# Both products of a convolution module computed from split weights and inputs, with the norm's root applied when a tile is read

## The chip, the cores and the metric

One core of a Trainium2 chip runs the whole program in one launch. The metric is device time in microseconds (us). All data are float32. The core's engines work from their own queues and wait on semaphores: PE (TensorE, matrix products into PSUM), DVE (VectorE), ACT (ScalarE), POOL (GpSimd) and SP, which issues most DMAs.

## The reference

One step of a two-layer trunk for 512 prompt tokens and 8 x 8 sample tokens (T = 576 columns), D = 1024, F = 2816 after rounding. Layer 0 mixes with RWKV-7, layer 1 with a causal convolution module; each layer then has a gated feed-forward part with a depthwise convolution of width 3:

```python
x = x + rms(mixer(rms(x, g0)), g1);  x = x + rms(conv_ffn(rms(x, g2)), g3)

# layer 1's mixer
h = x @ w_in + b_in                      # 1024 -> 2048
h = h[..., :C] * sigmoid(h[..., C:])     # the gate ("glu")
h, new_buf = causal_dwconv(h, buf, dw_w, dw_b)   # width 31
h = silu(layernorm(h, ln_w, ln_b))
return h @ w_out + b_out                 # 1024 -> 1024

# feed-forward
h, new_buf = causal_dwconv(x @ w_in, buf, dw_w, dw_b)   # width 3
g, u = split(h);  return (silu(g) * u) @ w_out
```

The outputs are the trunk's result and the new states of every layer.

## The kernel before

Channels lie on partitions: every activation is eight blocks (kt) of 128 x 576. A product's output tile is 128 channels x 576 tokens, in two halves of 288 columns and two PSUM banks; four such tiles fit. Tiles are numbered through the program (`TILES`, `TB`): `begin(t)` lets PE start tile t when tile t - 4 has been read (`tile_read`), and a finished tile raises `tile_full`.

There are two kinds of products. `gemm` (with `product`, L523) multiplies float32 by float32, 16 calls a tile, each of which the trace shows as two matmuls. `parts` (L870), used in both feed-forward parts, multiplies split operands: a weight block is rounded to fp32r by ACT (`w_hi`, L1272), POOL subtracts that from the block to get its low part (`w_lo`, L1961), activations are split by ACT (`high`, L1062) and DVE (L1445), and each product is the sum of high x high, high x low and low x high, 48 matmuls for eight blocks. The split activations are not normalised: the root of the RMS norm multiplies each tile when DVE reads it from PSUM.

The order in the second half of the program: feed-forward 0 (`ffn(0)`), its norm n3 and the residual (`postnorm`), norm n4 (`norm`, `prenorm`: squares by ACT, sums by PE, root by ACT, reciprocal and eight scalings by DVE), then the convolution module, norm n5, residual, norm n6, `ffn(1)`, and the end, which turns the result back to token rows.

In the module, `gemm("glu")` makes 16 tiles in pairs (value, gate). ACT reads both tiles of a pair into `gsig` (bias, sigmoid; L1348, L1350), DVE multiplies them into `gb` (L1841, L1843). The convolution of width 31 is divided: for blocks 4 to 7 PE multiplies with diagonals (`tap_tiles`, L995, `join`, L1004; the diagonals are written by POOL, L2065), for blocks 0 to 3 DVE makes 31 taps each (L1902). DVE also makes the sample tokens' convolution for all eight blocks (`decode_rows` L1869, `decode_sum` L1874, `decode_bias` L1879). DVE's order is written out by a loop: after every `GLU_EVERY` = 15 taps it takes the next pair from ACT, with the decode steps put between the taps that follow; two blocks' taps alternate. When all is done DVE gathers the newest rows (`newest`, L1852). PE turns them (`go`), then sums for the layernorm (`ln`), ACT and DVE normalise, ACT applies silu (L1384), and `gemm("co")` makes eight tiles.

A feed-forward part runs through `FSTEPS`: up steps (in loops of four tiles: gate and value of two hidden blocks) and down steps (eight tiles over 4 or 6 hidden blocks). In the up loop ACT issues two `w_hi`, silu, the hidden block's high part, and that again; POOL issues per tile one `w_lo` and then the copies of old and new rows (`tails`, L1969; L2008). Weights of the feed-forward parts pass through two ring slots and four split slots. Down tiles of 4 or 6 blocks are split at the full size of 8 blocks.

At the end SP stores 88 pieces of the new feed-forward state, and PE turns the output to token rows by float32 products with diagonals that hold the last gain (`y_rows`, L950), sums the last norm (L965) and DVE adds the residual (L1935).

Of the kernel before, what the change touches and what calls it, by code (L numbers as in the profile page):

```python
# [29 lines left out]
P = 128  # L30
# [75 lines left out]
for _name, _rows in PARAMS:  # L106
# [17 lines left out]
SQ_NORMS = ["n1", "n2", "n3", "n5", "n6", "n7"]  # L124
# [9 lines left out]
         ("f0", NFFN - 4), ("fo0", 2), ("d0", 4), ("n3", 1),  # L134
         ("gst", 4), ("n4", 1), ("glu", 2 * KT), ("dw", 2 * len(DW_PE)), ("go", 2), ("ln", 2), ("co", KT), ("n5", 1), ("fst1", 2), ("n6", 1),
# [10 lines left out]
XT_BEFORE = {4: (0,), 5: (1,), 6: (2, 3), 7: (4,)}  # L146

# [38 lines left out]
A_GB = REG  # L186
A_GR = A_GB + KT * GB
A_CO = A_GR + NGS
A_SIG = A_CO + REG
GLU_EVERY = 15  # L190
A_DIAG = A_SIG + 2 * T
A_MOVED = A_DIAG + len(DW_PE) * CW * 32
assert A_MOVED + 6 * SEQ <= A_FR
# [6 lines left out]
def build(nc, a, out):  # L200
    with ExitStack() as ctx:
# [42 lines left out]
        grows = arena[:, 4 * REG:4 * REG + NGG * P].rearrange("p (g n) -> p g n", n=P)  # L244
# [7 lines left out]
        gsig = region(A_SIG, 2)  # L252
# [40 lines left out]
        gain_diag = arena[:, A_H + 5 * D:A_H + 6 * D].rearrange("p (k n) -> p k n", n=P)  # L293
# [5 lines left out]
        def gain(n, kt):  # L299
# [8 lines left out]
                 "diag_ready", "ln_v", "gain_ready", "y_done", "dec_scaled", "vm_ready"]  # L308
# [11 lines left out]
                                           "h_hi", "h_lo", "hid32_ready", "hid_hi", "hid_lo")} for l in range(2)]  # L320
        block = ctx.enter_context(nc.Block())
# [32 lines left out]
        def _(eng):  # L354
# [76 lines left out]
            def ffn(l):  # L431
# [8 lines left out]
                eng.wait_ge(sm["tile_full"], TB[("wo", "co")[l]] + KT - 2)  # L440
# [24 lines left out]
            eng.wait_ge(sm["tile_full"], TB["d0"] + 1)  # L465
# [5 lines left out]
            weights("glu", a["conv_w_in"][0], [n // 2 + KT * (n % 2) for n in range(2 * KT)])  # L471

            def ffn_state(l):
                eng.wait_ge(sm["tile_read"], TB[f"fo{l}"] + 2)
                for g in range(7):
                    m = min(7, 2 * FT - 7 * g)
                    for q in range(m):
                        f = 7 * g + q
                        store(out["p_ffn"][l, 0, :, f * P:(f + 1) * P], ost[18 * q:18 * q + 2, g * P:(g + 1) * P])
                        store(out["s_ffn"][l, :, :, f * P:(f + 1) * P].rearrange("b w n -> (b w) n"), ost[18 * q + 2:18 * q + 18, g * P:(g + 1) * P])  # L480
# [3 lines left out]
            weights("co", a["conv_w_out"][0], range(RING))  # L484
# [8 lines left out]
            weights("co", a["conv_w_out"][0], range(KT), first=RING)  # L493
# [14 lines left out]
        def _(pe):  # L508
# [42 lines left out]
            def gemm(name, src, pre, first=0):  # L551

                for j in range(first, KT if name not in ("glu",) else 2 * KT):
# [328 lines left out]
            def ffn(l):  # L882
# [58 lines left out]
                if l == 0:  # L941
                    product(TB["n3"], sum_terms("n3"))

            def y_rows(g, ns):
# [3 lines left out]
                for n in ns:  # L948
                    pe.wait_ge(sm["tile_read"], down_tile(1, NFFN - KT, n) + 1)
                    ins = pe.matmul(ps[0:k, s + P * n:s + P * n + P], mb[:, n, g * P:g * P + k], gain_diag[:, n, :], start=True, stop=True)  # L950
                return ins

            def y_tiles():

                pe.wait_ge(sm["gain_ready"], 1)
                for g in range(3):
                    begin(TB["yt"] + g)
                    y_rows(g, range(KT - 1))
                t = TB["n7"]
# [7 lines left out]
                for g in range(5):  # L967
                    if g == 3:
# [3 lines left out]
                    y_rows(g, range(KT - 1, KT) if g < 3 else range(KT)).then_inc(sm["tile_full"], 1)  # L972

            ffn(0)
            pe.wait_ge(sm["gst_in"], 48)
            for t in range(4):
                transposes(TB["gst"] + t, [grows[:, g, :] for g in range(4 * t, min(4 * t + 4, NGG))])
            norm_sums("n4")
            gemm("glu", h, (sm["h_ready"], 0))
# [43 lines left out]
            gemm("co", cvo, (sm["z_ready"], 0))  # L1023
# [7 lines left out]
        def _(act):  # L1031
# [25 lines left out]
            def root(name):  # L1057
                take(TB[name])
                freed(f(two(tmp[:, 2, :]), wide(TB[name]), ACT.Sqrt, bias=con[:, C_EPS:C_EPS + 1]))  # L1059
# [207 lines left out]
            def w_hi(l, at, i=None):  # L1267
# [830 lines left out]
```

## Time and profile before

| | us |
|---|---|
| median of 3 runs | 1952.18 (1948.68 to 1953.13) |
| the profiled execution | 1949.16 |
| its span, first to last instruction | 1947.3 |
| PE busy | 1817.1 (93%) |
| DVE busy | 1147.7 (59%) |
| POOL busy | 568.2 (29%) |
| ACT busy | 522.9 (27%) |

The span is one execution on the chip. Busy time is a mean over stages with different limits, so a stage is read by itself. L-numbers are lines of the kernel. In a timeline a row is: start, duration, engine, line, operation, out<-in, count, and in brackets what ended an idle time before it.

### The profile page before, as it was taken

To read this page: it belongs to the slowest core of one execution; us is meant where nothing else is said; L and a number is where in the kernel's file an instruction comes from. 1 tells how busy PE (TensorE), PEld (TensorE's weight loads), DVE (VectorE), ACT (ScalarE), POOL (GpSimd) and SP (SyncE) were. 2 spreads that over 40 slices of the span, in tenths; PEclk is the share of its full clock that TensorE was granted. 3 is DMA by queue.
4 is the path that set the end of the run, shared out by engine and by line. 5 is a ranking of instruction groups with operands and counts; after the bars stand their busy time and mean duration, and the time that the engine had idled before them with its cause. 6 is when DMAs were issued, how large, how long until landed. Compare 5 with 4: busy or idle time off the path is not lost.

```text
span 1947.3 us, 43492 instructions
## 1 busy us (share of the span) xinstructions
PE 1817.1 (93%) x18515; PEld 1622.0 (83%) x18515; DVE 1147.7 (59%) x1913; ACT 522.9 (27%) x868; POOL 568.2 (29%) x512
## 2 busy tenths in 40 slices
PE   6999998999999979899999996999897979999998
PEld 5767768898886769899999994775576979999998
DVE  6148314655545047858385646999307868758384
ACT  2136211222223133222222232001424232222222
POOL 0000000211213044464545441000024455554543
PEclk8999989999998989899999998999898999999999
DMA  5212200000001421132322240211121223232322
GB/s 158 76 33 60 63 0 3 14 15 15 4 14 46 100 65 46 53 109 65 100 80 82 79 112 11 75 51 49 31 69 33 75 62 102 65 104 68 101 60 74
DMA packets 228801, 117.76 MB, mean 60 GB/s; under 512 B 26321, under 2 KB 226473, under 8 KB 228489
## 3 DMA queue, kind: packets, MB, share of 16 engines
q1 hardware_dynamic: 228035, 115.05, 20.9%
q8 instruction: 134, 2.20, 0.5%
q10 hardware_dynamic: 598, 0.24, 0.1%
q14 instruction: 34, 0.28, 0.0%
HBM read 109.31 MB, written 6.67 MB: 60 GB/s over the span
## 4 chain that ended last, share of the span: by engine, by line
PE 81%; DVE 12%; issue 4%; ACT 1%; DMA 1%; DVEq 1%; SPq 0%; POOL 0%; ACTq 0%
PE ps L870 37%; PE ps L523 26%; PE ps L659 12%; PE ps L600 2%; PE ps L995 2%; DVE tmp L1410 1%; DVE arena L1438 1%; DVE arena L1622 1%; DVE arena L1810 1%; DVE arena L1624 1%; DVE x L1442 1%; DVE arena L1814 1%; PE ps L534 1%; DVE arena L1628 1%; PE ps L1004 1%
## 5 line engine op out<-in xcount | busy, mean ns | idle before, releaser
L870 PE MATMUL ps<-hsplit,wsplit 128*128 128x288 f32 x4224 | 572.8, 298 | 26.7 <-DVE hsplit L1445 25.9
L870 PEld LDWEIGHTS ps<-hsplit,wsplit 128*128 128x128 f32 x4224 | 569.0, 190 | 29.4 <-issue 19.7
L523 PE MATMUL ps<-arena 128*128 128x288 f32 (+1 forms) x1728 | 428.4, 411 | 14.5 <-ACT arena L1384 6.5
L1961 POOL TENSOR_TENSOR wsplit<-arena,wsplit 128x1024 fp32r<-128x1024 f32 x152 | 366.9, 2417 | 244.3 <-ACT wsplit L1272 244.1
L523 PEld LDWEIGHTS ps<-arena 128*128 128x128 f32 (+1 forms) x1728 | 328.1, 191 | 114.2 <-issue 17.2
L870 PE MATMUL ps<-hidsplit,wsplit 128*128 128x288 f32 x2112 | 294.9, 302 | 23.9 <-POOL wsplit L1961 20.0
L870 PEld LDWEIGHTS ps<-hidsplit,wsplit 128*128 128x128 f32 x2112 | 291.2, 194 | 25.9 <-issue 16.5
L659 PE MATMUL ps<-arena 64*64 64x64 f32 (+2 forms) x7008 | 267.1, 229 | 22.5 <-DVE arena L1622 13.1
L659 PEld LDWEIGHTS ps<-arena 64*64 64x64 f32 x7008 | 238.7, 137 | 42.8 <-DVE arena L1622 18.2
L1272 ACT ACTIVATE wsplit<-arena 128x1024 fp32r<-128x1024 f32 x152 | 158.6, 1055 | 268.2 <-PE ps L870 169.2
L1809 DVE TENSOR_SCALAR arena<-arena,par 128x512 f32<-128x512 f32 x88 | 157.4, 1789 | 16.2 <-DVE arena L1795 15.6
L1949 POOL TENSOR_TENSOR tmp<-tmp 128x576 f32<-128x576 f32 x36 | 56.5, 1569 | 349.7 <-ACT tmp L1055 349.3
L1813 DVE SCALAR_TENSOR_TENSOR arena<-arena,par 128x512 f32<-128x512 f32 x176 | 132.3, 752 | 23.1 <-DVE arena L1814 5.8
L1410 DVE RECIPROCAL tmp<-tmp 128x576 f32<-128x576 f32 x7 | 26.3, 3753 | 154.7 <-ACT tmp L1059 143.7
L1778 DVE TENSOR_TENSOR arena<-arena,ps 128x576 f32<-128x576 f32 x48 | 35.8, 752 | 126.8 <-PE ps L870 126.8
L2022 POOL TENSOR_TENSOR hg<-arena 128x512 f32<-128x512 f32 x9 | 11.6, 1289 | 298.2 <-ACT hg L1169 298.2
L1330 ACT ACTIVATE hidsplit<-arena 128x576 f32 (+1 forms) x44 | 30.2, 686 | 244.3 <-DVE arena L1819 244.3
L2008 POOL COPY arena<-arena 128x16 f32 (+1 forms) x80 | 32.7, 409 | 185.9 <-DVE arena L1814 185.5
L1902 DVE SCALAR_TENSOR_TENSOR arena<-arena,par 128x512 f32<-128x512 f32 x120 | 83.6, 748 | 1.1
L2027 POOL TENSOR_TENSOR tmp<-tmp,hg 128x512 f32<-128x512 f32 x9 | 11.4, 1267 | 219.8 <-ACT tmp L1181 219.8
L1814 DVE SCALAR_TENSOR_TENSOR arena<-arena,par 128x64 f32<-128x64 f32 x176 | 64.0, 364 | 0.0
L1596 DVE TENSOR_TENSOR arena<-ps,con 128x256 f32<-128x256 f32 x18 | 7.6, 424 | 95.3 <-PE ps L659 95.3
(214 smaller groups left out, 1666.6 us busy)
## 6 DMA issues: line engine op xcount, KB each, us to landing
arena<-ffn_w_in SPq DMA_DIRECT2D x88, 512.0 KB, 3.9
arena<-ffn_w_out SPq DMA_DIRECT2D x48, 384.0 KB, 3.5
arena<-conv_w_in SPq DMA_DIRECT2D x16, 512.0 KB, 4.1
arena<-rwkv_wk SPq DMA_DIRECT2D x8, 512.0 KB, 7.5
arena<-rwkv_wr SPq DMA_DIRECT2D x8, 512.0 KB, 4.2
arena<-rwkv_wv SPq DMA_DIRECT2D x8, 512.0 KB, 4.3
arena<-rwkv_wo SPq DMA_DIRECT2D x8, 512.0 KB, 4.4
arena<-ffn_w_out SPq DMA_DIRECT2D x16, 256.0 KB, 2.7
```

Of the source, the lines that this page charges most:

```text
L523: ins = pe.matmul(ps[0:m, o:o + HALF], lhs, rhs[:, HALF * z:HALF * z + HALF], start=st, stop=sp)
L600: ins = pe.matmul(ps[m, o:o + HALF], lhs, rhs[:, HALF * z:HALF * z + HALF], start=start, stop=stop)
L659: ins = pe.matmul(o[e:e + HS], lhs[e:e + HS], rhs[e:e + HS], start=start, stop=stop)
L870: ins = pe.matmul(ps[:, s + 512 * z:s + 512 * z + HALF], lhs(u, i), rhs[:, v, j, HALF * z:HALF * z + HALF], start=i == 0 and n == 0, stop= ...
L1272: f(wsplit[:, at % 4, 0], ring[:, at % 2], ACT.Copy).then_inc(FF[l]["w_hi"], 1)
L1410: seq(v.reciprocal(tmp[:, 2, :], tmp[:, 2, :]))
L1809: v.tensor_scalar(cv[:, j, 0:SEQ], rp[:, 0:SEQ], tap(0), bias, ALU.mult, ALU.add).then_inc(chain, 1)
L1813: v.scalar_tensor_tensor(cv[:, j, 0:SEQ], rp[:, n:n + SEQ], tap(n), cv[:, j, 0:SEQ], ALU.mult, ALU.add).then_inc(chain, 1)
L1814: ins = v.scalar_tensor_tensor(cd, rd[:, :, n:n + DS], tap(n), cd, ALU.mult, ALU.add)
L1902: ins = v.scalar_tensor_tensor(dst, src, w, dst, ALU.mult, ALU.add)
L1949: p.tensor_tensor(tmp[:, 3, :], tmp[:, 0, :] if kt == 1 else tmp[:, 3, :], tmp[:, kt % 2, :], ALU.add).then_inc(sm["acc_add"], 1)
L1961: p.tensor_tensor(wsplit[:, at % 4, 1], ring[:, at % 2], wsplit[:, at % 4, 0].bitcast(F32), ALU.subtract)\
```

## The change

Both products of the module are made from split operands. `conv_product` takes the place of `gemm("glu")` and `gemm("co")`: three tiles side by side while the input's blocks arrive, then one after the other. The 24 weight tiles are split like those of the feed-forward parts, in program order on ACT (`conv_w_hi`) and POOL (`conv_w_lo`).

- n4: the residual's `postnorm` makes the split of x with gain 4; the sums of squares go over POOL as in the other norms; the reciprocal root goes into `rs4`. The eight scalings are gone.
- Reading a pair of glu tiles: DVE multiplies each tile by `rs4` from PSUM (two instructions), ACT applies the sigmoid in SBUF, DVE multiplies with the bias. `GLU_EVERY` is 5.
- The layernorm's output is split: ACT copies the high part after each silu, DVE subtracts.
- The turn of the old convolution rows (`gst`) goes ahead of n3's sums, and DVE, not ACT, reads them.
- Feed-forward: ACT's and POOL's order in the up loop is another; weights of down tiles are split at their own size (4 or 6 blocks).
- End: ACT scales the outputs (`scaled`), PE turns them with plain transposes; half of the last state's stores are issued by ACT.

```diff
+            conv_product("glu", GLU_W, 2 * KT, CV["h_lo"], "n4")      # was norm_sums("n4"); gemm("glu", h, ...)
+            conv_product("co", CO_W, KT, CV["z_lo"])                  # was gemm("co", cvo, ...)
...
+            def conv_product(name, first, count, ready, norm=None):
+                t0 = TB[name]
+                begin(t0 + LOOK - 1)
+                pe.wait_ge(CV["w_lo"], first + LOOK)
+                for kt in range(KT):
+                    if norm and kt == KT - 1:
+                        product(TB[norm], sum_terms(norm))
+                    pe.wait_ge(ready, kt + 1)
+                    for j in range(LOOK):
+                        ins = parts(t0 + j, weight(j), hsplit, kt, KT)
...
+                for j in range(LOOK, count):
+                    begin(t0 + j)
+                    pe.wait_ge(CV["w_lo"], first + j + 1)
+                    split_product(t0 + j, weight(j % 4), hsplit, KT)
...
             for n in range(KT):      # ACT, glu
+                for j in (2 * n + 4, 2 * n + 5):
+                    conv_w_hi(GLU_W + j)
+                act.wait_ge(sm["tile_read"], TB["glu"] + 2 * n + 2)
+                f(gsig[:, 0, :], gsig[:, 0, :], ACT.Sigmoid, bias=pcol("conv_b_in", KT + n))
...
             def glu(kt):             # DVE
+                dve.wait_ge(sm["tile_full"], ta + 1)
+                v.tensor_tensor(two(gsig[:, 1, :]), wide(ta), two(rs4), ALU.mult)
+                dve.wait_ge(sm["tile_full"], tb + 1)
+                v.tensor_tensor(two(gsig[:, 0, :]), wide(tb), two(rs4), ALU.mult)
+            def gate_rows(kt):
+                dve.wait_ge(sm["sig_ready"], kt + 1)
+                seq(v.scalar_tensor_tensor(gb[:, kt, NSTATE:NSTATE + SEQ], gsig[:, 1, 0:SEQ], b, gsig[:, 0, 0:SEQ], ALU.add, ALU.mult))
...
-                    late = [decode_sum, decode_bias]
+                    late = [gate_rows, decode_rows, decode_sum, decode_bias]
-                while len(active) < 2 and waiting and waiting[0][0] < done_glu:
+                while len(active) < 2 and waiting and waiting[0][0] < done_glu - bool(late):
...
+            for j in range(4, CO_W + 4):     # POOL, while the glu tiles are made
+                conv_w_lo(GLU_W + j)
+                if j - 4 < len(DW_PE):
+                    p.tensor_tensor(diag[:, m], ...)
...
+                    def iteration(i, n_hi):  # ACT, up loop
+                        w_hi(l, at + AHEAD, i, n_hi)
+                        w_hi(l, at + 1 + AHEAD, i, n_hi)
+                        gate(i, 0)
+                        w_hi(l, at + 2 + AHEAD, i, n_hi)
+                        hid_high(i, 0)
+                        w_hi(l, at + 3 + AHEAD, i, n_hi)
+                        gate(i, 1)
+                        hid_high(i, 1)
...
+                    def iteration(i, n_lo):  # POOL, up loop
+                        w_lo(at + AHEAD, i, n_lo)
+                        for j in range(1, 4):
+                            w_lo(at + j + AHEAD, i, n_lo)
+                            history(i, j - 1)
+                        history(i, 3)
...
-                    ins = pe.matmul(ps[0:k, s + P * n:s + P * n + P], mb[:, n, g * P:g * P + k], gain_diag[:, n, :], start=True, stop=True)
+                    ins = pe.transpose(ps[0:k, s + P * n:s + P * n + P], scaled_out[n][:, g * P:g * P + k], ident)
```

## Rows read from the trace of the kernel before

**Rows 1.** Windows: length, busy of PE, PEld, DVE, ACT, POOL, clock, DMA, GB/s.

```profile
1182.00:1188.00 6.00, 6.00 (x13) 4.28 (x14) 6.00 (x9) 2.05 (x3) 0.00 (x0) 0.50 0.01 3
...
1199.00:1325.00 126.00, 126.00 (x528) 98.29 (x544) 114.12 (x140) 12.60 (x17) 0.00 (x0) 0.99 0.19 54
...
1372.00:1399.00 27.00, 18.35 (x68) 12.77 (x66) 10.59 (x12) 11.60 (x18) 0.00 (x0) 0.89 0.07 15
1399.00:1466.00 67.00, 66.60 (x269) 51.84 (x269) 4.08 (x11) 20.32 (x29) 13.14 (x8) 0.97 0.25 74
```

**Rows 2.** The chain in order of time: start, time, engine, written tensor, line, matmuls.

```profile
1148.30 19.20 PE ps L870 x144
...
1171.09 3.77 DVE tmp L1410
...
1198.95 125.83 PE ps L523 x512
...
1372.62 8.01 PE ps L523 x32
...
1399.40 66.29 PE ps L523 x264
```

**Rows 3.** DVE's timeline in the glu stage.

```profile
1204.08 2.24 DVE L1837 COPY arena<-arena 128x240 f32<-128x240 f32 x8
1216.94 0.69 DVE L1841 TENSOR_TENSOR arena<-arena 128x512 f32<-128x512 f32 x1 [10.62 <-ACT arena L1350]
...
1217.93 3.78 DVE L1869 TENSOR_TENSOR tmp<-arena,par 128x1984 f32<-128x1984 f32 x1
1221.74 2.22 DVE L1874 TENSOR_REDUCE arena<-tmp 128x64 f32<-128x1984 f32 x1
...
1344.97 13.88 DVE L1902 SCALAR_TENSOR_TENSOR arena<-arena,par 128x512 f32<-128x512 f32 x18
```

**Rows 4.** Timeline of DVE and POOL in an up loop.

```profile
1129.30 0.75 DVE L1813 SCALAR_TENSOR_TENSOR arena<-arena,par 128x512 f32<-128x512 f32 x1 [0.15 <-DVE arena L1810]
1129.51 2.79 POOL L1961 TENSOR_TENSOR wsplit<-arena,wsplit 128x1024 fp32r<-128x1024 f32 x1 [0.42 <-ACT wsplit L1272]
...
1129.97 2.42 DVE L1814 SCALAR_TENSOR_TENSOR arena<-arena,par 128x64 f32<-128x64 f32 x1
...
1133.20 0.28 DVE L1814 SCALAR_TENSOR_TENSOR arena<-arena,par 128x64 f32<-128x64 f32 x1
```

**Rows 5.** Timeline of DVE and of POOL in another up loop.

```profile
1653.75 0.45 DVE L1793 TENSOR_TENSOR arena<-ps,tmp 128x288 f32<-128x288 f32 x1
...
1653.92 2.39 POOL L1961 TENSOR_TENSOR wsplit<-arena,wsplit 128x1024 fp32r<-128x1024 f32 x1 [1.78 <-ACT wsplit L1272]
```

**Rows 6.** Groups by line: busy, mean ns, idle before and its releasers.

```profile
L1961 POOL TENSOR_TENSOR wsplit<-arena,wsplit 128x1024 fp32r<-128x1024 f32 x152 | 366.9, 2417 | 244.3 <-ACT wsplit L1272 244.1
...
L870 PE MATMUL ps<-hidsplit,wsplit 128*128 128x288 f32 x2112 | 294.9, 302 | 23.9 <-POOL wsplit L1961 20.0 <-issue 3.9
...
L1778 DVE TENSOR_TENSOR arena<-arena,ps 128x576 f32<-128x576 f32 x48 | 35.8, 752 | 126.8 <-PE ps L870 126.8
...
L2065 POOL TENSOR_TENSOR arena<-con,par 128x992 f32<-128x992 f32 x4 | 8.5, 2163 | 6.3 <-PE ps L534 6.3
...
L1350 ACT ACTIVATE arena<-ps,par 128x576 f32<-128x576 f32 x8 | 5.9, 742 | 46.7 <-PE ps L523 46.7
```

**Rows 7.** DVE's timeline: the reciprocals of norms n5 and n6.

```profile
1466.49 3.75 DVE L1410 RECIPROCAL tmp<-tmp 128x576 f32<-128x576 f32 x1 [63.41 <-ACT tmp L1059]
...
1502.79 3.75 DVE L1410 RECIPROCAL tmp<-tmp 128x576 f32<-128x576 f32 x1 [6.23 <-ACT tmp L1059]
```

**Rows 8.** Timeline of ACT and of PE around feed-forward 0's first down step.

```profile
827.20 0.68 ACT L1330 ACTIVATE hidsplit<-arena 128x576 f32 x1 [5.85 <-DVE arena L1819]
...
831.41 15.33 PE L870 MATMUL ps<-hidsplit,wsplit 128*128 128x288 f32 x96 [4.41 <-POOL wsplit L1961]
```

**Rows 9.** ACT's timeline at the end of the program.

```profile
1936.98 0.26 ACT L1390 ACTIVATE tmp<-ps,con 128x4 f32<-128x4 f32 x1 [5.22 <-PE ps L965]
```

More of the change, by code:

```diff
@@ L146, with blocks @@
 XT_BEFORE = {4: (0,), 5: (1,), 6: (2, 3), 7: (4,)}
+def blocks(t):
+    at = 0
+    for kind, m0, m1 in FSTEPS:
+        n = 4 * (m1 - m0) if kind == "up" else KT
+        if t < at + n:
+            return KT if kind == "up" else m1
+        at += n
 def down_tile(l, at, n):
@@ L470, in _, with split_weights @@
             eng.wait_ge(FF[0]["hist_ready"], 2 * FT)
-            weights("glu", a["conv_w_in"][0], [n // 2 + KT * (n % 2) for n in range(2 * KT)])
+            def split_weights(first, src, order):
+                for j, n in enumerate(order):
+                    if first + j >= RING:
+                        eng.wait_ge(CV["w_lo"], first + j - RING + 1)
+                    wtile(WB["glu"] + first + j, src, n)
+            split_weights(GLU_W, a["conv_w_in"][0], [n // 2 + KT * (n % 2) for n in range(2 * KT)])
             def ffn_state(l):
@@ L482, in _ @@
             ffn_state(0)
-            weights("co", a["conv_w_out"][0], range(RING))
+            split_weights(CO_W, a["conv_w_out"][0], range(KT))
             eng.wait_ge(sm["tile_read"], TB["go"] + 2)
@@ L551, in gemm @@
             def gemm(name, src, pre, first=0):
-                for j in range(first, KT if name not in ("glu",) else 2 * KT):
+                for j in range(first, KT):
                     w = WB[name] + j
@@ L941, in ffn @@
                 if l == 0:
+                    pe.wait_ge(sm["gst_in"], 48)
+                    for t in range(4):
+                        transposes(TB["gst"] + t, [grows[:, g, :] for g in range(4 * t, min(4 * t + 4, NGG))])
                     product(TB["n3"], sum_terms("n3"))
@@ L1313, in ffn @@
                             if at + n + AHEAD < NFFN:
-                                w_hi(l, at + n + AHEAD)
+                                w_hi(l, at + n + AHEAD, nf=blocks(at + n + AHEAD))
                             if m0 + m1 == FT:
@@ L1406, in after, with norm_scale @@
                     dve.wait_ge(sm["vec_done"], done[0])
-            def norm_scale(name, first=0):
+            def norm_scale(name, first=0, dst=None):
                 dve.wait_ge(sm["tile_read"], TB[name] + first + 1)
-                seq(v.reciprocal(tmp[:, 2, :], tmp[:, 2, :]))
+                seq(v.reciprocal(tmp[:, 2, :] if dst is None else dst, tmp[:, 2, :]))
                 after()
-            def prenorm(name, n, ready=None):
-                norm_scale(name)
-                if ready:
-                    dve.wait_ge(sm["tile_read"], ready)
-                for kt in range(KT):
-                    v.scalar_tensor_tensor(h[:, kt, :], x[:, kt, :], gain(n, kt), tmp[:, 2, :], ALU.mult, ALU.mult)\
-                        .then_inc(sm["h_ready"], 1)
             xs = [0]
             def postnorm(name, n, split=None):
-                if split is not None:
+                w = CV
+                if split is not None and split[1] is not None:
                     w = FF[split[1]]
@@ L1447, in postnorm @@
                 xs[0] += KT
-                if split is not None:
+                if split is not None and split[1] is not None:
                     norm_scale(("n2", "n6")[split[1]])
```

228 lines of the change are left out of this document (148 added, 80 removed).

## The prediction

> **What bounds the kernel now.** I read the windows by stage first. While the 16 glu tiles are made, PE is busy for all of 126 us, and DVE for 114 of the same 126 [rows 1]: the stage belongs to PE, but DVE has almost nothing left to give. The chain of waits in order of time then gives the price of either kind of product. A glu tile costs 32 of the float32 matmuls, 512 of which take 125.83, so 0.246 each and 7.86 a tile; 144 matmuls of split parts take 19.20, so 0.133 each, and 48 of them make a tile in 6.40 [rows 2]. DVE's timeline in that stage shows what it does for each pair, and that it runs without a break from 1216.94 to 1344.97 + 13.88 = 1358.85 [rows 3]. PE starts the layernorm's sums at 1372.62 [rows 2], so DVE has 13.8 to spare there, and no more. Last come the rows in which DVE and POOL work at once [rows 4, 5].
>
> **Glu, on PE.** 16 tiles fall from 125.8 to 102.4, and the first three start while the residual is still being added. Taken alone that is 23 us and more. But a tile can start only when the tile four before it has been read, and the reader is now DVE, in an order in which each pair's reads stand behind the former pair's decode steps and five taps.
>
> **Glu, on DVE.** Its work between the first gate row and the last tap is now 1358.85 - 1216.94 = 141.9 [rows 3]. Added are 16 reads from PSUM by a product with one SBUF operand, 0.75 each (the nearest row has the same shape and sources [rows 6]), 12.0 in all; and eight waits for ACT's sigmoid, which now stands between two steps of DVE: 0.74 [rows 6] and two handovers of 0.03, 6.4 in all. ACT's own reads go, but ACT was idle there.
>
> When does DVE begin? The residual after n3 now has the shape of the one after n5, with split and squares: from the start of n5's reciprocal at 1466.49 to the end of n6's at 1502.79 + 3.75 is 40.05 [rows 7]. n3's reciprocal started at 1171.09 [rows 2]; four PSUM reads by DVE (0.67 each by columns, 2.7 together) now precede it, most of it inside the wait for the last square: I take 1.1, between 0 and 2.7. So n4's reciprocal ends at 1212.2, the eight state copies and a memset take 2.24 [rows 3] and about 0.3, and the first pair is read at 1214.8. Without anything else the last tap would end at 1214.8 + 141.9 + 12.0 + 6.4 = 1375.1.
>
> **The port that DVE and POOL share.** In this stage POOL did nothing before [rows 1]. Now it makes 16 low parts and four diagonals there. In rows 4 POOL's low part is held 0.4 beyond its usual 2.4 until DVE's L1813 ends, and then DVE's next instruction L1814, which is 0.28 when alone, takes 2.42 and ends as POOL's does: with two operands in SBUF, each waits for the other, and a waiting POOL gets in ahead of DVE's queue. A DVE instruction that reads PSUM and one SBUF operand is not held: 0.45 as POOL starts [rows 5]. The taps have the form of L1813 and L1814. POOL's time is 16 x 2.42 + 4 x 2.16 = 47.3 [rows 6]. The first two low parts and diagonals (9.2) fall on n4's reciprocal and the first sigmoid. Of the rest I let 3 fall on the reads and the reduction, which has one operand: ACT issues both high parts of a pair right after the sigmoid, so POOL starts as DVE goes into gate, tap and the decode product. That leaves 35, between 25 (a third of it in the free 1.5 + 0.8 + 2.2 of a pair's cycle) and 43.
>
> A pair's cycle on DVE is then 1.5 reads, 0.8 sigmoid, 1.0 gate, 3.8 and 2.2 for decoding, 0.2 bias, about 3.6 for five taps, 13.1 in all, plus 4.8 for two low parts: 17.9 against PE's 12.8. DVE is the bound; when the eighth pair is read, 89 of 124 taps are left, some 62 us, against PE's tap tiles that took 1324.78 to 1372.62. The last tap ends at 1375.1 + 35 = 1410.1. PE has the turning of the gathered rows ahead of the sums, so DVE's gather (short copies, 2.2 with PE's turn, by the eight in rows 3) is on the path too: the sums start at 1412.3 in place of 1372.62, **39.7 later**.
>
> PE will then have waited some 30 us. After the wait ahead of 1182, 13 matmuls took 6.0, 0.46 each, at a granted clock of 0.50, the 1.2 GHz level [rows 1], where the layernorm's 32 took 8.01 [rows 2]. I take 6 us at that level, so **3 more**; between 0 and 7 (all 32 at it).
>
> The Trainium skill's page "SBUF — State Buffer", section "Who interferes with whom", goes one step beyond these rows: there a plain copy between SBUF places can run in a two-port mode that holds the shared pair too. No run here shows it for the eight state copies, as POOL was idle beside them.
>
> **Layernorm and the out product.** Eight tiles go from 8 x 7.86 = 62.9 to 51.2, 11.7 less. But the first block starts later: DVE's eight multiplications now stand ahead of the first subtraction, and ACT's copy behind each silu; six to seven instructions of 0.75 more, 4.5. The fifth tile's weights are split only after ACT has read tile 0 and POOL added a square; about 1. Net **-6.2**, between -9 (start hidden) and -2.
>
> **Feed-forward.** PE waits for low parts of down weights 20.0 in all [rows 6], almost all in the first down step, where the fifth tile's split comes after ACT's last high part of the hidden blocks (827.20), which DVE's pace sets, and PE resumes at 831.41 [rows 8]. In the new order that is still so: `w_hi` of the fifth down tile stands behind the up loop. What is won is half of one ACT and one POOL instruction, about 1.7 each time, and less blocking of DVE in the loop's last round; what is lost is that two low parts now follow each other early in each round, and hold DVE's tap instructions twice. I take -1.5 for each part, **-3**, between -14 and +6. The other down steps have no such wait.
>
> **End.** The transposes are shorter, but n7's root on ACT at 1936.98 [rows 9], which the last additions wait for, now stands behind 44 DMA issues on ACT in four groups; **-0.5**, between -3 and +3.
>
> **Sum.** 39.7 + 3 - 6.2 - 3 - 0.5 = +33.0. On the profiled execution's 1949.16 that is 1982.2; the median of the runs shown lies 3.0 above it, so 1985.2 on that. I take 1983.
>
> **Rivals.** (1) POOL yields. If DVE's queue keeps the shared port while it is full, the low parts slip into the reads, the sigmoid's wait and the reduction (4.5 a cycle against 4.8), and the 35 is gone: sums at 1377.3, total 33 - 35 = -2, 1947, faster to the same. For it: weights are made four tiles ahead, so POOL has time. Against it: in rows 4 POOL got in at the first end of a DVE instruction. It decides from the point where less than 6 of the 35 are left: then the time is within 4 us of before. (2) The feed-forward order pays fully: all 20.0 of rows 6 go, with another 10 hidden behind it in DVE's slower start; 33 - 27 = +6, 1955. Against it: the fifth tile's place. (3) Half of POOL's time is hidden: 33 - 17 = +16, 1965. (4) The copies contend: each of the first alternates with a POOL operation, 2.16 + 2.42 + 2.16 = 6.7 before the first read, 1990. That is the rule of the page named above.
>
> **How the numbers follow.** Forecast 0.5, its own range 1968 to 1996 (the bounds of the port, the clock and the feed-forward); (1) 0.2, (2) 0.1, (3) 0.1, (4) 0.1. About 0.2% (4 us) is what a measurement of this kernel can tell from no change. Of (1), whose 1947 lies at that edge and to which an error in the feed-forward or end can add, 0.14 is faster and 0.06 the same; of (2), 0.04 faster, 0.04 the same and 0.02 slower; all of the rest is slower: 0.18, 0.10, 0.72. The range leaves out the lower end of (1) and the top of (4): 1942 to 1996.
>
> **What would show it.** DVE with next to no idle time from the first glu read to the last tap; taps and decode products of 2 to 6 us where a low part runs; PE's wait before the glu tiles ended by DVE's reads; 30 us of idle PE before the layernorm's sums, ended by DVE's gather; the out product's tiles at 6.4; the 4.4 us wait before the first down step's fifth tile still there. Wrong would be: taps of 0.75 beside running low parts (then 1), or layernorm sums that PE's joins release.

## The result, and the profile after

| | before | after |
|---|---|---|
| median (us) | 1952.66 (1948.68 to 1953.73, 4 runs) | 1967.53 (1967.30 to 1969.09, 4 runs) |
| ratio after to before | | 1.0092, 95% interval 1.0065 to 1.0120 |
| span of the profiled execution | 1947.3 | 1965.5 |
| PE busy | 1817.1 | 1786.4 |
| DVE busy | 1147.7 | 1196.2 |
| POOL busy | 568.2 | 595.5 |

The change makes the kernel slower, by about 15 us in the medians and 18 in the two profiled executions, although PE has 31 us less to do. The time of each stretch is taken between the instructions in the two traces that end it:

| stretch | before | after | difference |
|---|---|---|---|
| up to the products behind n2's sums | 742.3 | 741.8 | -0.5 |
| feed-forward 0, to its last down tile | 425.2 | 419.8 | -5.4 |
| n3, n4, glu, taps, to the layernorm's sums | 205.1 | 243.6 | +38.5 |
| layernorm and out product, to n5's reciprocal | 93.9 | 86.4 | -7.5 |
| feed-forward 1, to its last down tile | 463.8 | 459.2 | -4.5 |
| end | 17.0 | 14.7 | -2.4 |
| span | 1947.3 | 1965.5 | +18.2 |

The chain of waits after, in order of time (start, time, engine, written tensor, line, instructions), stands against [rows 2]:

```profile
1142.40 19.19 PE ps L895 x144
...
1364.99 34.46 DVE arena L2008 x52
...
1402.78 0.83 DVE arena L1961 x8
1403.65 1.54 PE ps L559 x6
1405.19 8.44 PE ps L548 x32
1436.83 51.86 PE ps L895 x384
...
1491.58 3.77 DVE tmp L1511
```

Where PE's glu product set the time, 125.83 in one piece, the chain now runs through DVE's taps (L2008). The out product fell from 66.29, which holds eight matmuls of n5's sums, to 51.86. The windows after show the same (length, then busy of PE, PEld, DVE, ACT, POOL; clock, DMA, GB/s):

```profile
1206.00:1343.00 137.00, 111.87 (x1105) 101.15 (x1103) 129.16 (x101) 20.92 (x25) 49.48 (x20) 0.89 0.24 65
1343.00:1405.00 62.00, 30.00 (x540) 15.60 (x528) 60.46 (x99) 7.86 (x14) 0.00 (x0) 0.76 0.01 1
1405.00:1432.00 27.00, 18.57 (x65) 13.03 (x64) 10.62 (x12) 10.93 (x16) 0.00 (x0) 0.88 0.07 14
```

In [rows 1] PE was busy for all of the glu stage; now PE waits 25 of 137 us, each time for DVE's read of a tile, and DVE waits 8. For the 62 us after that DVE is alone on the path. DVE's timeline shows why, where [rows 3] had the steps of a pair without POOL (start, duration, engine, line, operation; one pair from 1261.89 on, and rows of earlier pairs ahead of it):

```profile
1206.47 7.64 DVE L1932 COPY arena<-arena 128x240 f32<-128x240 f32 x8
...
1223.66 2.22 DVE L1981 TENSOR_REDUCE arena<-tmp 128x64 f32<-128x1984 f32 x1
...
1227.75 0.74 DVE L1939 TENSOR_TENSOR hg<-ps,arena 128x576 f32<-128x576 f32 x1
...
1261.89 0.74 DVE L1939 TENSOR_TENSOR hg<-ps,arena 128x576 f32<-128x576 f32 x1
...
1264.21 0.75 DVE L1948 SCALAR_TENSOR_TENSOR arena<-hg,par 128x512 f32<-128x512 f32 x1 [0.91 <-ACT hg L1449]
...
1265.19 2.88 DVE L2008 SCALAR_TENSOR_TENSOR arena<-arena,par 128x512 f32<-128x512 f32 x1
1268.00 6.32 DVE L1976 TENSOR_TENSOR tmp<-arena,par 128x1984 f32<-128x1984 f32 x1
...
1279.12 0.81 DVE L1939 TENSOR_TENSOR hg<-ps,arena 128x576 f32<-128x576 f32 x1
```

and POOL's at the same times, low parts (L2067) and diagonals (L2211):

```profile
1219.64 5.78 POOL L2211 TENSOR_TENSOR arena<-con,par 128x992 f32<-128x992 f32 x1
...
1227.74 1.92 POOL L2211 TENSOR_TENSOR arena<-con,par 128x992 f32<-128x992 f32 x1
...
1265.13 5.20 POOL L2067 TENSOR_TENSOR wsplit<-arena,wsplit 128x1024 fp32r<-128x1024 f32 x2 [12.06 <-ACT wsplit L1324]
```

Two low parts start 0.06 before a tap and end at 1270.33. The tap takes 2.88 instead of some 0.7, the decode product 6.32 instead of 3.78; both have two operands in SBUF. Not held are instructions with one operand in SBUF of two other kinds: the read from PSUM at 1227.75 takes 0.74 beside a diagonal, and the reduction at 1223.66 takes 2.22, as in [rows 3], while a diagonal ends at 1225.42 beside it. The cycle is 1279.12 - 1261.89 = 17.2 us. The eight state copies, 2.24 in [rows 3], took 7.64: one by one in the trace, the first three took 1.72, 2.58 and 2.08, each beside one of POOL's first operations, and the five behind them 0.36 each.

PE then stood idle for 30.32 us before it turned the gathered rows, and the wait in front of the first down step's fifth tile is shorter than in [rows 8] (PE after):

```profile
826.42 14.42 PE L895 MATMUL ps<-hidsplit,wsplit 128*128 128x288 f32 x96 [2.76 <-POOL wsplit L2079]
...
1403.65 1.54 PE L559 MATMUL ps<-con,arena 128*120 128x128 f32 x6 [30.32 <-DVE arena L1961]
```

### The profile page after: what moved, and what is told of

The parts are those of the page before. It is cut to its first block, busy times and chain, and to the rows that moved or that the text cites. A ratio compares the mean times of both kernels' runs of the same rounds, so it can differ in the third digit from the quotient of the medians.

```text
span 1965.5 us, 43919 instructions
## 1 busy us (share of the span) xinstructions
PE 1786.4 (91%) x18835; PEld 1630.9 (83%) x18835; DVE 1196.2 (61%) x1941; ACT 531.9 (27%) x898; POOL 595.5 (30%) x542
## 4 chain that ended last, share of the span: by engine, by line
PE 70%; DVE 21%; issue 5%; ACT 2%; DMA 1%; DVEq 1%; SPq 0%; ACTq 0%; POOL 0%
PE ps L895 39%; PE ps L548 16%; PE ps L684 12%; DVE arena L2008 4%; DVE tmp L1976 2%; PE ps L625 2%; DVE arena L1533 1%; DVE tmp L1511 1%; DVE arena L1717 1%; DVE arena L1981 1%; DVE x L1537 1%; PE ps L559 1%; DVE arena L1719 1%; DVE hsplit L1540 1%; DVE arena L1901 1%
## 5 line engine op out<-in xcount | busy, mean ns | idle before, releaser
L895 PE MATMUL ps<-hsplit,wsplit 128*128 128x288 f32 x5376 | 740.8, 300 | 69.1 <-DVE hsplit L1540 39.3
L895 PEld LDWEIGHTS ps<-hsplit,wsplit 128*128 128x128 f32 x5376 | 734.4, 193 | 74.7 <-issue 43.8
L2079 POOL TENSOR_TENSOR wsplit<-arena,wsplit 128x1024 fp32r<-128x1024 f32 (+2 forms) x152 | 325.1, 2143 | 328.9 <-ACT wsplit L1317 328.4
L895 PEld LDWEIGHTS ps<-hidsplit,wsplit 128*128 128x128 f32 x2112 | 288.1, 192 | 16.4 <-DVE arena L1886 10.4
L684 PEld LDWEIGHTS ps<-arena 64*64 64x64 f32 x7008 | 238.8, 137 | 42.8 <-DVE arena L1717 18.2
L548 PE MATMUL ps<-arena 128*128 128x288 f32 (+1 forms) x960 | 238.5, 410 | 1.8 <-DMA arena<-rwkv_wk 1.1
L548 PEld LDWEIGHTS ps<-arena 128*128 128x128 f32 (+1 forms) x960 | 180.3, 189 | 59.4 <-ACT arena L1155 3.8
L1317 ACT ACTIVATE wsplit<-arena 128x1024 fp32r<-128x1024 f32 (+2 forms) x152 | 142.4, 944 | 308.4 <-PE ps L895 235.1
L1904 DVE SCALAR_TENSOR_TENSOR arena<-arena,par 128x512 f32<-128x512 f32 x176 | 155.8, 885 | 23.1 <-DVE arena L1905 5.8
L1900 DVE TENSOR_SCALAR arena<-arena,par 128x512 f32<-128x512 f32 x88 | 93.1, 1058 | 15.7 <-DVE arena L1886 15.2
L2008 DVE SCALAR_TENSOR_TENSOR arena<-arena,par 128x512 f32<-128x512 f32 x120 | 90.9, 824 | 0.2
L2067 POOL TENSOR_TENSOR wsplit<-arena,wsplit 128x1024 fp32r<-128x1024 f32 x24 | 60.1, 2513 | 80.5 <-ACT wsplit L1324 80.5
L1914 DVE TENSOR_TENSOR hidsplit<-arena,hidsplit 128x576 f32 (+1 forms) x44 | 46.0, 1045 | 43.1 <-ACT hidsplit L1411 43.1
```

The lines of the kernel that those rows point to most:

```text
L548: ins = pe.matmul(ps[0:m, o:o + HALF], lhs, rhs[:, HALF * z:HALF * z + HALF], start=st, stop=sp)
L684: ins = pe.matmul(o[e:e + HS], lhs[e:e + HS], rhs[e:e + HS], start=start, stop=stop)
L895: ins = pe.matmul(ps[:, s + 512 * z:s + 512 * z + HALF], lhs(u, i), rhs[:, v, j, HALF * z:HALF * z + HALF], start=i == 0 and n == 0, stop= ...
L1317: f(wsplit[:, at % 4, 0, 0:nf], ring[:, at % 2, 0:nf], ACT.Copy).then_inc(FF[l]["w_hi"], 1)
L1900: v.tensor_scalar(cv[:, j, 0:SEQ], rp[:, 0:SEQ], tap(0), bias, ALU.mult, ALU.add).then_inc(chain, 1)
L1904: v.scalar_tensor_tensor(cv[:, j, 0:SEQ], rp[:, n:n + SEQ], tap(n), cv[:, j, 0:SEQ], ALU.mult, ALU.add).then_inc(chain, 1)
```

## Is it the port? Two experiments on the changed kernel

The ratios from here on are to runs of the kernel before made beside each experiment; their medians lay between 1948.64 and 1950.80, so times of different experiments can be compared to about 2 us.

**Short low parts.** The low parts that POOL makes during the glu stage write only the first of eight blocks; seven blocks of these are left out, so the output differs. All other work and every handover stay.

```diff
+                nb = 1 if 4 <= j < CO_W + 4 else KT
-                p.tensor_tensor(wsplit[:, j % 4, 1], ring[:, w % RING], wsplit[:, j % 4, 0].bitcast(F32), ALU.subtract).then_inc(CV["w_lo"], 1)
+                p.tensor_tensor(wsplit[:, j % 4, 1, 0:nb], ring[:, w % RING, 0:nb], wsplit[:, j % 4, 0, 0:nb].bitcast(F32), ALU.subtract).then_inc(CV["w_lo"], 1)
```

> The changed kernel, but POOL makes only one of the eight blocks of the low part for the 16 weight tiles that it splits while the glu tiles are made (the other seven keep old values, so the products lack these parts). All waits and all DVE, ACT and PE instructions stay. Theory (the port that DVE and POOL share): DVE is no longer held in gate, tap and decode product, twelve times about 2.0 us and some of the diagonals' time; the layernorm's sums start 24 to 30 us earlier and the run takes 1938 to 1944. Rival (the handovers: DVE reads PSUM and waits for ACT's sigmoid in each pair): nothing of that changes, so within 4 us of 1967.5.

Measured: 1937.59 (1937.18 to 1939.65), ratio to before 0.9942 (0.9928 to 0.9957), 30 us under the changed kernel. Its decode product on DVE, and a short low part on POOL:

```profile
1239.25 4.09 DVE L1976 TENSOR_TENSOR tmp<-arena,par 128x1984 f32<-128x1984 f32 x1
...
1239.52 4.81 POOL L2068 TENSOR_TENSOR wsplit<-arena,wsplit 128x128 fp32r<-128x128 f32 x1 [0.48 <-ACT wsplit L1324]
```

and the start of its layernorm's sums in the chain:

```profile
1375.51 9.57 PE ps L548 x32
```

The sums start 29.7 us earlier, and the whole time follows (1937.59 is just under the 1938 to 1944 expected). DVE's reads, the sigmoid's wait and the order are the same, so the handovers are not what costs; POOL's time at the shared port is. The holding works both ways: the low part shown, 0.47 where it gets in first, started behind the decode product's start and took 4.81. The diagonals still contend here. PE still waits 30.79 for DVE's gather: even without the full low parts it is DVE that sets the start.

**State copies ahead of n4's reciprocal**, where POOL is idle: the line moves behind the memset and the eight copies of the old rows.

```diff
-            norm_scale("n4", dst=rs4)
...
+            norm_scale("n4", dst=rs4)
```

> The changed kernel with DVE's eight copies of the old convolution rows ahead of n4's reciprocal, where DVE waits 6.3 us for ACT's root and POOL is idle. Theory (the copies hold the shared port and alternated with POOL's first low parts and diagonals): the copies fall from 7.6 to 2.2 us and go into the wait; the first read of a glu tile comes up to 7.6 us earlier, part of it given back where the gate then meets the second diagonal: 1960 to 1964. Rival (the copies were long for another reason, their own access pattern): only 2.2 us at most, 1965 to 1967, and copies that still take 7 us.

Measured: 1964.85 (1964.52 to 1966.33), ratio 1.0091 (1.0062 to 1.0120). On DVE:

```profile
1196.18 2.47 DVE L1930 COPY arena<-arena 128x240 f32<-128x240 f32 x8
...
1208.35 2.36 DVE L1948 SCALAR_TENSOR_TENSOR arena<-hg,par 128x512 f32<-128x512 f32 x1 [0.92 <-ACT hg L1449]
```

The copies fall from 7.64 to 2.47, so what held them was POOL. The first read came 8.0 us earlier (1206.01), but the gate (0.75 in the changed kernel's pair) now met a POOL operation, 2.36. Of the 8 us, 4.9 were left at the layernorm's sums (1400.29): POOL's work does not go away, it meets something else. In the time 2.7 were left, between the theory's range and the rival's; the other 2.2 are PE's behind the sums' start (the sums 9.09 instead of 8.44, the out product 53.37 instead of 51.86). The copies decide for the theory. By the Trainium skill's page "SBUF — State Buffer", section "Who interferes with whom", plain copies can take both ports and then exclude GpSimd. The trace agrees: 0.31 each alone, 0.95 each on average beside POOL.

## What each part is worth alone

**Feed-forward and end alone**, on the kernel before (the out product and glu as before):

```diff
-                    with pool.Fori(0, m1 - m0 - last) as i:
...
+                    def iteration(i, n_lo):
+                        w_lo(at + AHEAD, i, n_lo)
+                        for j in range(1, 4):
+                            w_lo(at + j + AHEAD, i, n_lo)
+                            history(i, j - 1)
...
-                    ins = pe.matmul(ps[0:k, s + P * n:s + P * n + P], mb[:, n, g * P:g * P + k], gain_diag[:, n, :], start=True, stop=True)
+                    ins = pe.transpose(ps[0:k, s + P * n:s + P * n + P], scaled_out[n][:, g * P:g * P + k], ident)
```

> The kernel before with the feed-forward and end parts of the change alone; the convolution module as before. Theory: the traces show 5.4 and 4.5 us less in the two feed-forward parts and 2.2 at the end, whatever the module does: 1952.7 - 12 = 1940 to 1942. Rival (these were gained because the module left other data in place, or they sit off the path here): 1948 or more.

Measured: 1936.69 (1932.65 to 1938.10), ratio 0.9937 (0.9917 to 0.9958): some 14 us faster than before, where 3.5 were forecast for these parts. In its trace the feed-forward parts are 5.4 and 5.9 shorter and the end 2.4.

**The out product split as well, glu left in float32.** The first four of its weight tiles are split once PE has made all glu tiles.

```diff
-            gemm("co", cvo, (sm["z_ready"], 0))
+            conv_product("co", CO_W, KT, CV["z_lo"])
+                f(hsplit[:, 0, kt, :], cvo[:, kt, :], ACT.Copy).then_inc(CV["z_hi"], 1)
+            for j in range(4):
+                conv_w_hi(j)
```

> The former with the out product alone from split parts: the glu product, n4 and DVE's order in the glu stage stay as before, so POOL splits no weights while DVE makes its taps; the first four low parts are made after the diagonals' tiles. Theory: the layernorm's sums start where they did before, and the out product gives the 7.3 us that the changed kernel's trace shows there: 1933 to 1936, faster than both kernels. Rival (the four low parts, made late, hold DVE's subtractions for the layernorm, or come too late for the first tiles): 1938 to 1942.

Measured: 1929.57 (1925.78 to 1934.29), ratio 0.9909 (0.9874 to 0.9943). That is 7.1 under the former run. From the layernorm's sums to n5's reciprocal it takes 88.1 (93.9 before, 86.4 in the changed kernel): the four low parts, made beside the sums, hold DVE's eight subtractions for the layernorm, 6.78 instead of the 5.44 of the kernel before. So of the change's two products one pays; the glu product costs more than the out product, the feed-forward and the end give.

**Weights of down tiles at their own size, old order.**

```diff
+def blocks(t):
...
+        n = 4 * (m1 - m0) if kind == "up" else KT
+        if t < at + n:
+            return KT if kind == "up" else m1
...
-                f(wsplit[:, at % 4, 0], ring[:, at % 2], ACT.Copy).then_inc(FF[l]["w_hi"], 1)
+                f(wsplit[:, at % 4, 0, 0:nf], ring[:, at % 2, 0:nf], ACT.Copy).then_inc(FF[l]["w_hi"], 1)
-                    p.tensor_tensor(wsplit[:, at % 4, 1], ring[:, at % 2], wsplit[:, at % 4, 0].bitcast(F32), ALU.subtract)
+                    p.tensor_tensor(wsplit[:, at % 4, 1, 0:nf], ring[:, at % 2, 0:nf], wsplit[:, at % 4, 0, 0:nf].bitcast(F32), ALU.subtract)
```

> The kernel before with one thing of the change: weights of down tiles are split at their own size (4 or 6 blocks in place of 8). The order of ACT and POOL in the up loops, the module and the end stay as before. Theory (the sizes do it: in the last round before the first down step POOL holds DVE for half the time, and the fifth tile's split is shorter; the new order gives nothing, or costs): the two feed-forward parts take 5 us less each, as with the whole feed-forward change, or a little more: 1940 to 1943. Rival (the order does it: the third down tile's high part no longer waits for a hidden block): 1 to 2 us less each, 1946 to 1949.

**The new order on ACT and POOL, all splits at full size.**

```diff
+                        w_hi(l, at + AHEAD, i, n_hi)
+                        w_hi(l, at + 1 + AHEAD, i, n_hi)
+                        gate(i, 0)
+                        w_hi(l, at + 2 + AHEAD, i, n_hi)
+                        hid_high(i, 0)
...
+                        iteration(i, KT)
```

> The kernel before with the new order of ACT and POOL in the up loops alone; all weights split at the full size of 8 blocks. Theory (two low parts one behind the other hold DVE's taps early in each round, and DVE's pace sets the fifth down tile): about 4 us more in each feed-forward part, 1955 to 1960. Rival (the order lets the third down tile be split earlier, and the sizes are not needed for that): 1944 to 1948.

Measured: the sizes 1933.20 (1929.16 to 1937.22), ratio 0.9923 (0.9892 to 0.9953), with feed-forward 0 9.6 us and feed-forward 1 8.8 us shorter; the order 1954.21 (1950.48 to 1956.70), ratio 1.0021 (1.0008 to 1.0033), about 4 us slower. The sizes give more than the 1940 to 1943 expected; the order costs less than the 1955 to 1960 expected, in its trace 1.4 us in feed-forward 0 and 2.5 in feed-forward 1 instead of 4 in each. The two parts of one edit pull apart. DVE's groups in a round of the up loop (busy, mean ns) show how. The round before the first down step, in the kernel before:

```profile
L1809 DVE TENSOR_SCALAR arena<-arena,par 128x512 f32<-128x512 f32 x4 | 6.5, 1616 | 0.8 <-DVE arena L1795 0.8
L1813 DVE SCALAR_TENSOR_TENSOR arena<-arena,par 128x512 f32<-128x512 f32 x8 | 6.0, 752 | 1.2 <-DVE arena L1810 0.3 <-DVE arena L1814 0.3
L1810 DVE TENSOR_SCALAR arena<-arena,par 128x64 f32<-128x64 f32 x4 | 3.3, 826 | 0.0
```

The same round with half-size splits:

```profile
L1838 DVE SCALAR_TENSOR_TENSOR arena<-arena,par 128x512 f32<-128x512 f32 x8 | 6.0, 752 | 1.2 <-DVE arena L1835 0.3 <-DVE arena L1839 0.3
L1834 DVE TENSOR_SCALAR arena<-arena,par 128x512 f32<-128x512 f32 x4 | 2.7, 681 | 0.8 <-DVE arena L1820 0.8
...
L1835 DVE TENSOR_SCALAR arena<-arena,par 128x64 f32<-128x64 f32 x4 | 1.2, 305 | 0.0
```

A round of full-size splits in the new order (769.72 to 798.33):

```profile
L1841 DVE SCALAR_TENSOR_TENSOR arena<-arena,par 128x512 f32<-128x512 f32 x8 | 10.0, 1249 | 1.2 <-DVE arena L1838 0.3 <-DVE arena L1842 0.3
L1837 DVE TENSOR_SCALAR arena<-arena,par 128x512 f32<-128x512 f32 x4 | 3.4, 850 | 0.8 <-DVE arena L1823 0.8
L1838 DVE TENSOR_SCALAR arena<-arena,par 128x64 f32<-128x64 f32 x4 | 3.4, 838 | 0.0
```

Before, POOL's four low parts of a round held the two kinds of TENSOR_SCALAR: 6.5 + 3.3. With half the work on POOL they take 2.7 + 1.2, which is 5.9 less, and that round, from one hidden block's high part on ACT to the next of its place, is 6.0 shorter (799.54 to 827.20 before, 798.76 to 820.41 here). In the new order the held instructions are the taps: 10.0 instead of 6.0, against 3.1 won on L1837, and the round is 28.6 instead of 27.8. So the port sets the pace of the feed-forward's start too. The means hide how a single instruction is held. Of the four of 128x64 in the round before, one ran beside a low part of POOL:

```profile
802.69 2.39 DVE L1810 TENSOR_SCALAR arena<-arena,par 128x64 f32<-128x64 f32 x1
```

The Trainium skill's page "SBUF — State Buffer", section "Who interferes with whom", counts tensor_scalar among the operations that can hold the pair. These rows agree: 2.39 beside the low part, 0.30 to 0.31 for the three others.

PE and ACT at the end of that round with half-size splits, against [rows 8]: the wait is 2.86 instead of 4.41, and ACT's last high part comes 6.8 earlier (820.41), of which 0.8 was there when the round began. The 96 matmuls behind the wait take 13.03 instead of 15.33; with the round's 6.0 and the wait's 1.5 that is 9.8, about feed-forward 0's 9.6.

```profile
823.30 13.03 PE L880 MATMUL ps<-hidsplit,wsplit 128*128 128x288 f32 x96 [2.86 <-POOL wsplit L1986]
```

**Everything that pays:** float32 glu, split out product, the end, the sizes, the old order.

```diff
-                        w_hi(l, at + AHEAD, i, n_hi)
...
+                        for q in range(2):
+                            w_hi(l, at + 2 * q + AHEAD, i, n_hi)
+                            w_hi(l, at + 2 * q + 1 + AHEAD, i, n_hi)
+                            gate(i, q)
+                            hid_high(i, q)
```

> The kernel before with the out product alone from split parts, the new end, and the short splits of the down weights, but ACT's and POOL's old order in the up loops. Theory (the sizes gain 9.6 and 8.8 in the two feed-forward parts, and the new order gives 4.2 and 4.4 of that back): 8 to 9 us below the same kernel with the new order, which took 1929.6: 1920 to 1923, the fastest of all. Rival (the new order's price is paid only beside a module that stays as before, or was a difference between the runs): 1928 to 1931.

Measured: 1925.97 (1919.00 to 1930.15), ratio 0.9867 (0.9844 to 0.9891); the expected numbers were some 3 to 6 us too low. Its median is the lowest of all: 26 us under before by that ratio, some 42 under the change. Against the same kernel with the new order (ratio 0.9909) the two intervals overlap, so the order's price here, 3.6 in the medians, is not clear of the noise. Its chain has the float32 glu product in one piece, then the joins, and no stretch in which DVE's taps set the time:

```profile
1189.72 127.30 PE ps L543 x512
...
1364.55 8.01 PE ps L543 x32
...
1397.24 52.85 PE ps L890 x384
```

## Can the split glu be made to pay?

With two low parts in each pair's cycle DVE is the bound, so work was taken from DVE. In each of these the fifth block's taps go to PE (five blocks there, three on DVE).

**Five blocks on PE, and nothing else:**

```diff
-DW_DVE, DW_PE = (0, 1, 2, 3), (4, 5, 6, 7)
+DW_DVE, DW_PE = (0, 1, 2), (3, 4, 5, 6, 7)
```

> The changed kernel with block 3's taps on PE and nothing else. Theory: DVE's last tap ends 31 x 0.70 = 21.7 earlier, at 1381; PE's last join 12.3 later, at 1386, and decides: sums at 1387, 18 earlier, 1949 to 1951. Rival (DVE is still the bound because each pair's cycle, not the taps behind it, is what counts): sums at 1395 or later, 1957 or more.

**That, the copies early, and the out product's first four low parts behind DVE's last tap:**

```diff
+                if j == CO_W:
+                    pool.wait_ge(sm["conv_done"], len(DW_DVE))
```

> The changed kernel with three edits that all take DVE off the path in the glu stage: block 3's taps go to PE (five blocks there, three on DVE), the state copies stand ahead of the reciprocal, and POOL makes the out product's first four low parts after DVE's last tap. Theory (DVE's work and the port set the layernorm's start): 31 taps of 0.70, 4.7 of the copies and 9.7 of POOL go, 36 in all, until PE's tap tiles are the bound, which with one tile more (12.3) end near 1375: the sums start about 30 us earlier, 1937 to 1942. Rival (PE's start of the tap tiles, which waits for DVE's reads of the last pair, decides already): sums at 1385 or later, 1950.

Measured: five blocks alone 1950.84 (1943.80 to 1952.84), ratio 1.0008 (0.9993 to 1.0023), sums at 1388.81. Taking 31 taps from DVE brings the sums 16.4 forward and the time 16.7 down, so DVE's work was the bound. With the two other edits 1946.04 (1936.01 to 1948.52), ratio 0.9976 (0.9959 to 0.9993), the sums are at 1385.23 where 1375 was expected. The miss is in DVE's timeline of the second:

```profile
1365.41 8.63 DVE L2009 SCALAR_TENSOR_TENSOR arena<-arena,par 128x512 f32<-128x512 f32 x11
...
1374.15 9.49 DVE L1962 COPY arena<-arena 128x64 f32<-128x64 f32 x8
```

and POOL's:

```profile
1374.12 9.47 POOL L2068 TENSOR_TENSOR wsplit<-arena,wsplit 128x1024 fp32r<-128x1024 f32 x4 [88.69 <-DVE arena L2009]
```

The taps did end 12.8 us earlier than with five blocks alone (1386.79), but the four low parts, let go by the last tap, held the eight small copies of the gather for their whole 9.47; with five blocks alone these take 0.90. Two more runs put the low parts behind the gather. In the first the wait was for a count that layer 0 had already raised, so POOL made them among the taps, and it shows five blocks with the copies early and no more:

```diff
-                    pool.wait_ge(sm["conv_done"], len(DW_DVE))
+                    pool.wait_ge(sm["gath_ready"], 1)
```

> As the kernel with five blocks on PE, early copies and late low parts of the out product, but POOL begins those low parts after DVE's gather instead of after DVE's last tap. Theory: there the gather's eight copies met the low parts at the shared port (9.49 us instead of 0.90), and that is the 8.6 us by which its layernorm sums came late. Then the gather takes 0.9 again, the sums start at about 1376.6 (1385.2 before), and the time is about 1937.5. Rival: the low parts, now beside the layernorm's own work on DVE, hold that instead: sums at 1376.6 all the same, but the out product starts late, and the time is 1942 to 1946.

The same with the old order in the up loops:

> The same with ACT's and POOL's order of before in the up loops. Theory: the new order costs some 4 to 5 us in the two feed-forward parts, so about 1933 and still 5 to 8 above the kernel with float32 glu tiles and a split out product (1926). Rival: with the glu stage's other timing the order makes no difference: 1937.

and with the wait for the second count:

```diff
-                    pool.wait_ge(sm["gath_ready"], 1)
+                    pool.wait_ge(sm["gath_ready"], 2)
```

> Five blocks on PE, early copies, and the out product's first four low parts behind DVE's gather, with the wait for the second of that semaphore's two counts (the first is raised in layer 0, so the run with the first count had the low parts back among the taps). Theory: the low parts cost DVE their 9.5 us wherever DVE has work of two operands or copies in SBUF, and nothing behind the gather, where DVE waits for PE's sums: the last tap ends at about 1374, the gather takes 0.9 as in the run with the low parts among the taps, the layernorm's sums start at about 1376 (1384.5 and 1385.2 in the two others), and the time is about 1936.5. Rival: PE's joins end at 1373.5 there and the layernorm's subtractions meet the last low part, so that 2 to 5 of the 8.5 come back: 1939 to 1942.

Measured: 1944.73 (1943.16 to 1946.85), ratio 0.9983 (0.9970 to 0.9995), last tap at 1382.7 and sums at 1384.5; with the old order 1938.12 (1935.99 to 1942.93), ratio 0.9948 (0.9934 to 0.9963), 6.6 less; with the wait as meant 1937.14 (1929.61 to 1939.57), ratio 0.9929 (0.9902 to 0.9955). DVE in the last:

```profile
1365.40 10.20 DVE L2009 SCALAR_TENSOR_TENSOR arena<-arena,par 128x512 f32<-128x512 f32 x13
1375.52 0.28 DVE L1960 COPY arena<-arena 128x240 f32<-128x240 f32 x1
1375.71 0.90 DVE L1962 COPY arena<-arena 128x64 f32<-128x64 f32 x8
```

and PE:

```profile
1376.67 0.87 PE L560 MATMUL ps<-con,arena 128*120 128x128 f32 x6 [1.64 <-DVE arena L1962]
1377.38 7.93 PE L549 MATMUL ps<-arena,con 128*128 128x288 f32 x32
```

The same four low parts cost about 7 to 8 us at the start of the sums among the taps or beside the gather. Where DVE waits for PE the rows show no cost: DVE's first subtraction for the layernorm comes 8.6 behind the start of the sums with them (1386.02) and without them (1393.12 in the run with the first count). PE's joins end at 1369.61 + 5.42 = 1375.03 and DVE's taps at 1375.52, so neither has anything left to give the other. Even so the sums start 13 later than with float32 glu tiles (1364.55 in the fastest kernel): 4.3 of it in feed-forward 0, where the order of the up loops differs, 0.9 ahead of that, and the rest in the stage itself. That version with the old order was not tried; the two gains, 7.6 and 6.6, would together give about 1930.5 by these runs, an estimate.

## Why the prediction was right or wrong

The forecast was 1983, slower; measured 1967.5. The likeliest case was the one that happened, and its main step held, with terms off on both sides of it. The size was not right: +33.0 was forecast, +18.2 measured in the traces, and 1967.5 lies inside the full range of 1942 to 1996 but just under the forecast's own 1968 to 1996. Rival (3)'s 1965 is nearer, by chance: it hides half of POOL's 35, and 28 of them were paid.

- **DVE and the port: right, by two errors that cancel.** Counted from feed-forward 0's end, the sums were forecast after 1412.3 - 1167.5 = 244.8 and came after 243.6. The first read was forecast 47.3 after that end and came 52.5 after it, as the copies took 5.4 more: that was rival (4), given 0.1, and its mechanism was true beside the forecast (three copies, each beside a POOL operation, 6.4 where it had 6.7). From the first read to the last tap 195.3 were forecast and 188.5 measured, so POOL's 35 was 28 if the other terms held, inside its bounds of 25 to 43; the cycle is 17.2 where 17.9 was worked out. Rival (1), POOL yielding, fell: taps take 2.9 beside the low parts, and short low parts gave back 30.
- **The clock: too large.** Forecast +3 after 30 us of idle PE; the 32 sums took 8.44 against 8.01. The granted clock did fall to 0.50, the 1.2 GHz level, while PE idled, and the turn of the gathered rows still ran at it (windows after, columns as above):

```profile
1390.00:1403.60 13.60, 0.00 (x0) 0.00 (x0) 13.46 (x28) 0.00 (x0) 0.00 (x0) 0.50 0.00 1
...
1405.20:1407.00 1.80, 1.80 (x6) 1.27 (x6) 0.00 (x0) 0.60 (x1) 0.00 (x0) 0.66 0.04 9
1407.00:1409.00 2.00, 2.00 (x10) 1.58 (x9) 0.00 (x0) 0.00 (x0) 0.00 (x0) 1.00 0.06 12
```

In the sums it was back at 1.00 from 1407.00 on. The step that failed is "I take 6 us at that level", carried over from the 13 matmuls after 1182.

- **The out product: right.** Forecast -6.2; the start came 4.9 later (4.5 forecast) and the product took 12.3 less (11.7); the 1 for the fifth tile did not come. Together -7.5.
- **The feed-forward: mis-sized, the largest error.** Forecast -3 for both, measured -9.9, inside the bounds of -14 to +6. The step that failed is "What is won is half of one ACT and one POOL instruction": the fifth tile's split was counted, and the "less blocking of DVE in the loop's last round" beside it had no figure. The whole round before a down step has four splits at the smaller size, and what they save is mostly DVE's time at the port, 5.9 in one round. The other half of the sentence, that the new order holds DVE's taps, was right: about 4 us alone, 3.6 and 6.6 beside the sizes. Rival (2), by which all 20.0 of the waits and 10 more would go, did not happen: 2.76 of the 4.41 in [rows 8] stayed.
- **The end:** forecast -0.5, measured -2.4; n7's root did not wait for ACT's DMA issues but for PE, 3.08 where [rows 9] has 5.22:

```profile
1955.39 0.26 ACT L1491 ACTIVATE tmp<-ps,con 128x4 f32<-128x4 f32 x1 [3.08 <-PE ps L978]
```

From the forecast sum of +33.0 to the measured +18.2 there are 14.8: 6.9 from the feed-forward, 4.3 from the layernorm's stage (-7.5 in place of 3 - 6.2, most of it the clock), 1.9 from the end, 1.2 from the glu stage, and 0.5 ahead of n2.

What stays open: the order alone cost 4 us by its own run, but 6.6 and 3.6 in the two other pairs of kernels that differ in it. In the traces it costs feed-forward 0 1.4 us with full-size splits and 4.2 with the smaller ones (both pairs), and feed-forward 1 2.5, and 2.6 and 1.4. Why feed-forward 0 loses more to it with the smaller splits is not shown.

## What to carry to other kernels

Time saved on PE is worth no more than the engine that reads its tiles can spare: look at that engine's slack in the same stage (here 13.8 us of DVE for 23 us of PE) before moving work to it. Splitting weights on POOL beside a busy DVE is paid twice, once by POOL and once by whatever DVE has at that moment with two operands in SBUF, or as a copy or tensor_scalar there; put such work where DVE waits, or make it smaller. An edit with two halves should be timed in halves: the sizes gave 17 us and the order took 4 back.

## What was not expected of the hardware

- Eight copies of 128 x 64, 0.9 us in all, took 9.49 beside four POOL subtractions of 2.4. One by one in the trace, two copies go with each subtraction, one of 0.18 to 0.19 as it starts and one of 2.33 until it ends, so the stretch is POOL's time, whatever DVE's own.
- By the chain, PE came back from some 30 us of idling with the 32 sums at 8.44 in the changed kernel, 9.09 with early copies and 9.57 with short low parts; after 10.22 us of idling they took 8.51, and after waits of under 2 us, in the other runs with five blocks, 7.78. So a long wait cost 0.7 to 1.8 us in the sums, not 3.
- A TENSOR_SCALAR, with one operand in SBUF beside its scalars, was held by POOL as the two-operand taps were: 2.39 us for 128 x 64 beside a low part, 0.30 without. The trace of the kernel before had this already.
